# Hybrid encoder layer on eight cores: another order of transfers, queries, gates and first maxima in the own-token stage

### What does this kernel compute?

```python
h = _rmsnorm(x, norm1_w[l])
u = jnp.einsum('bld,de->ble', h, w_in[l])                      # 1024 -> 3328 columns
u_q, u_ff, u_fb, u_i, u_g, a_q, a_k, a_v = jnp.split(u, splits, axis=-1)
# recurrence group (4 heads of 128, chunks of 64 tokens)
q = jax.nn.silu(u_q)
f = lb + (1.0 - lb) * jax.nn.sigmoid(zf); k = (1.0 - lb) * jax.nn.sigmoid(-zf)
o = _rmsnorm(o_fwd + o_bwd, norm_w) * jax.nn.silu(u_g)
# attention group
q = _apply_rope(_rmsnorm(a_q, q_norm_w)); k = _apply_rope(_rmsnorm(a_k, k_norm_w))
p = jax.nn.softmax(q @ k.T * dh ** -0.5); o_att = _rmsnorm(p @ v, out_norm_w)
x = x + concat(o, o_att) @ w_out[l]
gate, up = split(_rmsnorm(x, norm2_w[l]) @ w_gate_up[l])
x = x + (silu(gate) * up) @ w_down[l]
return _rmsnorm(x, final_norm_w)
```

### What does the change do?

It changes the order of the engines' lists in the own-token stage. Weight transfers of FB0 + 1, Q0 and AQ0 are issued ahead of the stores that stood before them. ScalarE takes the forward logarithms before it rounds Q0; VectorE weights the forward keys before it copies slot 7's key tokens. The attention queries are computed tile by tile (both column halves of token tile 0, then of tile 1), squared on ScalarE, and tile 0 is normalised, rotated and split sooner. Silu replaces Sigmoid and a product on VectorE, for the recurrence's queries and the output gate. The gate's two token tiles have a bank each; its first column half runs in this stage, the second one in attention, between the turned queries and the first maxima, which now start before the recurrence's output products. Some small tiles share memory with others to make room.

```diff
+    def gate_bank(t):
+        return (ps_kv, ps_v[0])[t]
+
+    def silu_gate(act, t):
+        act.wait_ge(g_done, t + 1)
+        nc.scalar.activation(gate[:, t, :], gate_bank(t)[:, :], ACT.Silu, scale=own_rstd(t)).then_inc(g_ready, 1)
+
+    def gate_half(pe, half, t):
+
+        if half == 0:
+            if t == 0:
+                pe.wait_ge(masked, 1)
+            else:
+                pe.wait_ge(q_squared, 1)
+        wait_weights(pe, G0 + half)
...
+        last = split_products(nc, gate_bank(t)[:, half * HALF:(half + 1) * HALF], (lambda k: t_hi[:, k, toks], lambda k: t_lo[:, k, toks]),
+                              (lambda k: hi[:, k, :], lambda k: lo[:, k, :]), KD)
+        if half == 1:
+            last.then_inc(g_done, 1)
...
+            if j == SLOTS - 1:
+                for i in half_chunks(FB0 + 1):
+                    load_chunk(i)
             store_values(j)
         load_rope(SLOTS)
-        for i in half_chunks(FB0 + 1):
+        for i in half_chunks(Q0):
             load_chunk(i)
         store_keys(SLOTS - 1)
-        for n in (Q0, Q0 + 1):
+        for n in (Q0 + 1, AQ0):
             for i in half_chunks(n):
                 load_chunk(i)
         store_values(SLOTS)
-        for n in (AQ0, AQ0 + 1):
-            for i in half_chunks(n):
-                load_chunk(i)
+        for i in half_chunks(AQ0 + 1):
+            load_chunk(i)
         store_keys(SLOTS)
...
+        def silu_queries(pair):
+
+            act.wait_ge(q_z, pair + 1)
+            part = slice(2 * pair, 2 * pair + 2)
+            nc.scalar.activation(q[:, part, :], q[:, part, :], ACT.Silu).then_inc(q_ready, 1)
...
+        own_sigmoids(0, 0)
         round_half(FB0 + 1)
-        own_sigmoids(0, 0)
         own_sigmoids(0, 1)
+        own_logarithms(0)
         take_turned_keys(SLOTS - 1)
         round_half(Q0)
-        own_logarithms(0)
         own_exponentials(0)
...
-        round_half(AQ0)
         take_turned_keys(SLOTS)
         own_logarithms(1)
+        round_half(AQ0)
         round_half(AQ0 + 1)
         own_exponentials(1)
         for pair in range(2):
...
+            silu_queries(pair)
         take_own_keys(0)
         round_half(G0)
...
         own_gate_inputs(0, 0)
         own_gate_inputs(0, 1)
         remainders(FB0 + 1)
-        remainders(Q0)
         dve.wait_ge(r_const, 1)
         decays(0)
+        remainders(Q0)
+        keys_in(0)
         take_keys(SLOTS - 1)
-        keys_in(0)
         take_kv(SLOTS)
...
         own_gate_inputs(1, 1)
+        decays(1)
         remainders(AQ0)
-        decays(1)
+        remainders(AQ0 + 1)
         for pair in range(2):
...
+            query_inputs(pair)
         keys_in(1)
...
-        for t in range(OT):
-            dve.wait_ge(g_sig, t + 1)
-            nc.vector.scalar_tensor_tensor(out=gate[:, t, :], in0=ps_kv[:, :], scalar=own_rstd(t), in1=gate[:, t, :],
-                                           op0=ALU.mult, op1=ALU.mult).then_inc(g_ready, 1)
...
         turn_own_keys(0)
-        query_half(0)
+        query_tile(0)
         turn_own_keys(1)
...
         add(0)
-        query_half(1)
+        query_tile(1)
         add(1)
-        gate_of(0)
+        for t in range(OT):
+            gate_half(pe, 0, t)
         add(2)
-        gate_of(1)
...
-            output_states(pe, 1)
             turn_queries(0, 0)
-            turn_queries(0, 1)
-            output_scores(pe, 1, False)
+            gate_half(pe, 1, 0)
             pe.wait_ge(k_here, 16 * KVH)
             for d in range(2):
                 pe.wait_ge(done["joined"][d], NCH - 1)
             score_for_max(0)
-            for i, c in enumerate((2, 0, 3)):
+            gate_half(pe, 1, 1)
+            turn_queries(0, 1)
+            score_for_max(1)
+            for i, c in enumerate((1, 2, 0)):
                 output_states(pe, c)
-                score_for_max(2 * i + 1)
-                output_scores(pe, c, i == 2)
                 score_for_max(2 * i + 2)
-            for m in range(7, LEAD):
+                output_scores(pe, c, False)
+                score_for_max(2 * i + 3)
+            output_states(pe, 3)
+            output_scores(pe, 3, True)
+            for m in range(8, LEAD):
                 score_for_max(m)
             turn_queries(1, 0)
```

More of the change, by code:

```diff
@@ L198, in project_and_recur @@
     xT, gain = held(early, "xT", [P, KD, OWN]), held(early, "norm1_gain", [P, KD])
-    diag = [held(early, f"rstd_diagonal{t}", [P, P]) for t in range(OT)]
+    diag = [mem[f"rstd_diagonal{t}"] for t in range(OT)]
     sig_p, sig_n = held(early, "sig_p", [P, HG, OWN]), held(early, "sig_n", [P, HG, OWN])
     k_out, k_tok = mem["k_weighted"], mem["k_tokens"]
-    decay, ones = held(early, "log_decay", [P, HG, OWN + 1]), held(early, "scan_ones", [P, OWN + 1])
+    decay, ones = held(early, "log_decay", [P, HG, OWN + 1]), mem["scan_ones"]
     logits = held(early, "lb_logits_sb", [P, GATE_SETS + 2, 2, HG])
@@ L221, in project_and_recur, with per_head @@
     scores = [restart[:, d * OT * HG * CHUNK:(d + 1) * OT * HG * CHUNK].rearrange("p (t c) -> p t c", t=OT) for d in range(2)]
-    q_sq = flat(r_neg[0]).rearrange("p (t h c) -> p t h c", t=OT, c=DH)
+    q_sq = flat(q).rearrange("p (t h c) -> p t h c", t=OT, c=DH)
+    def per_head(t, first, width):
+        return flat(t)[:, first * AH * DH:first * AH * DH + AH * width].rearrange("p (h c) -> p h c", c=width)
+    q_prep0 = {**q_prep, "scaled": per_head(r_neg[1], 0, DH), "rotated": per_head(r_neg[1], 1, DH),
+               "work": [flat(r_neg[0])[:, w * AH * DH // 2:(w + 1) * AH * DH // 2].rearrange("p (h c) -> p h c", c=DH // 2) for w in range(4)]}
     recur.close()
@@ L254, in project_and_recur @@
     logs, cums, exps = sem("r_log_f_ready"), sem("r_cumulative_ready"), sem("r_exponentials_ready")
-    q_z, q_act, q_ready = sem("r_q_input"), sem("r_q_sigmoid"), sem("r_q_ready")
+    q_z, q_ready = sem("r_q_input"), sem("r_q_ready")
     k_in_ready, q_in_ready, spanned = sem("r_k_in_ready"), sem("r_q_in_ready"), sem("r_spans_ready")
@@ L261, in project_and_recur @@
     o_done = sem("r_o_done")
-    aq_ready, q_sums, q_rooted = sem("queries_ready"), sem("q_sums"), sem("q_rooted")
-    g_done, g_sig, g_ready = sem("g_done"), sem("g_sigmoid"), sem("g_ready")
+    aq_first, aq_ready = sem("first_queries_done"), sem("queries_ready")
+    q_squared, q_summed, q_rooted, q_inverted = sem("q_squared"), sem("q_summed"), sem("q_rooted"), sem("q_inverted")
+    g_done, g_ready = sem("g_done"), sem("g_ready")
     done = {"columns": (g_done, OT), "gate": g_ready, "keys": key_stored, "values": val_stored, "o": o_done, "own_values": (v_done, OT * (SLOTS + 1)),
-            "states": state_ready, "joined": joined, "queries": aq_ready, "output_banks": ps_t}
+            "states": state_ready, "joined": joined, "queries": q_squared, "query_roots": (q_inverted, OT), "output_banks": ps_t}
     FIRST_HALF, HALF_K = 2, 2 * CHUNK_K
@@ L365, in scaled_by_gain @@
         return eng.tensor_mul(x_of(j), x_of(j), gain[:, :].unsqueeze(2).to_broadcast([P, KD, OWN]))
+    def gate_bank(t):
[10 more added lines that the diff above has]
+        wait_weights(pe, G0 + half)
+        hi, lo = set_hi[(G0 + half) % BUFFERS], set_lo[(G0 + half) % BUFFERS]
+        t_hi, t_lo = hT[SLOTS % 2]
+        toks = slice(t * P, (t + 1) * P)
+        last = split_products(nc, gate_bank(t)[:, half * HALF:(half + 1) * HALF], (lambda k: t_hi[:, k, toks], lambda k: t_lo[:, k, toks]),
+                              (lambda k: hi[:, k, :], lambda k: lo[:, k, :]), KD)
+        if half == 1:
+            last.then_inc(g_done, 1)
     def own_rstd(t):
@@ L699, in scale_states, with take_queries, query_roots @@
                 last.then_inc(state_ready[d], 1)
+        def silu_queries(pair):
+            act.wait_ge(q_z, pair + 1)
+            part = slice(2 * pair, 2 * pair + 2)
+            nc.scalar.activation(q[:, part, :], q[:, part, :], ACT.Silu).then_inc(q_ready, 1)
+        def take_queries(t):
+            if t == 0:
+                act.wait_ge(aq_first, 1)
+            else:
+                act.wait_ge(own_done, after_unit(AQ0 + 1))
+            product = ps_v[t][:, :].rearrange("p (h c) -> p h c", c=DH)
+            nc.scalar.activation(queries[:, t, :, :], product, ACT.Copy, scale=own_rstd(t)).then_inc(aq_ready, 1)
+            act.wait_ge(q_in_ready, 2)
+            nc.scalar.activation(q_sq[:, t, :, :], product, ACT.Square, scale=own_rstd(t)).then_inc(q_squared, 1)
+        def query_roots(t):
+            act.wait_ge(q_summed, t + 1)
+            nc.scalar.activation(q_root[:, t, :], q_total[:, t, :], ACT.Sqrt, bias=eps[:, :], scale=1.0 / DH).then_inc(q_rooted, 1)
+        own_sigmoids(0, 0)
         round_half(FB0 + 1)
-        own_sigmoids(0, 0)
         own_sigmoids(0, 1)
+        own_logarithms(0)
         take_turned_keys(SLOTS - 1)
         round_half(Q0)
-        own_logarithms(0)
         own_exponentials(0)
@@ L719, in _ @@
         for pair in range(2):
```

(101 more changed lines are left out.)

### What did one profiled run look like?

One profiled execution on the slowest core, in us unless ns is written; L12 is line 12 of the kernel. 1 busy time (PEld: TensorE's weight loads), 2 busy tenths in 40 slices (PEclk: granted clock), 3 DMA queues, 4 the chain that ended last, 5 costly groups with the idle time before them and its releaser, 6 DMA issues.

```text
span 719.1 us, 10701 instructions; the slowest of 8 cores (705.3 to 719.1 us)
## 1 busy us (share of the span) xinstructions
PE 668.0 (93%) x4280; PEld 604.8 (84%) x4280; DVE 408.5 (57%) x586; ACT 388.1 (54%) x534; POOL 260.1 (36%) x151
## 2 busy tenths in 40 slices
PE   8878999999999999599786899999899999999995
PEld 7777899999999898499674688878699999999994
DVE  4548656375676682659726788854663333333334
ACT  5566646264857563567602688794463333333432
POOL 3226033045547273000046121110445555555550
PEclk9867888888999999799988699999999999999998
DMA  7971224052626313256332111106256665665621
GB/s 204 229 242 58 77 74 148 4 195 74 216 80 218 98 76 109 89 157 206 135 84 78 58 30 31 58 1 211 82 153 200 186 194 178 185 195 178 190 73 60
DMA packets 32849, 91.96 MB, mean 128 GB/s; under 512 B 6368, under 2 KB 12640, under 8 KB 31456
## 3 DMA queue, kind: packets, MB, share of 16 engines
q1 hardware_dynamic: 32800, 91.28, 40.8%
HBM read 85.99 MB, written 5.28 MB: 127 GB/s over the span
## 4 chain that ended last, share of the span: by engine, by line
PE 68%; DVE 14%; ACT 7%; DMA 6%; issue 3%; SPq 1%; POOL 1%; DVEq 0%; ACTq 0%
PE ps_gu L81 6%; PE ps_gu L83 6%; PE ps_gu L82 6%; PE ps_pv L1500 4%; PE ps_value L81 3%; PE ps_value L82 3%; PE ps_value L83 3%; PE ps_y L2074 3%; PE ps_y L2075 3%; PE ps_y L2076 3%; DVE log_decay L809 2%; PE ps_max L1478 2%; PE ps_gate L83 2%; PE ps_gate L82 2%; PE ps_gate L81 2%
## 5 line engine op out<-in xcount | busy, mean ns | idle before, releaser
L1896 POOL TENSOR_TENSOR gu_lo<-w_chunk,gu_hi 128x1024 fp32r<-128x1024 f32 x44 | 107.4, 2461 | 87.9 <-ACT gu_hi L1907 87.9
L81 PE MATMUL ps_gu<-hT_hi,gu_hi 128*128 128x256 f32 x352 | 99.7, 283 | 0.3 <-POOL gu_lo L1896 0.3
L83 PE MATMUL ps_gu<-hT_hi,gu_lo 128*128 128x256 f32 x352 | 99.5, 283 | 0.0
L82 PE MATMUL ps_gu<-hT_lo,gu_hi 128*128 128x256 f32 x352 | 98.7, 280 | 0.0
L81 PE MATMUL ps_gate<-hT_hi,w_half_hi 128*128 128x256 f32 x288 | 85.4, 297 | 4.3 <-DVE hT_lo L791 4.3
L82 PE MATMUL ps_gate<-hT_lo,w_half_hi 128*128 128x256 f32 x288 | 84.8, 294 | 0.0
L83 PE MATMUL ps_gate<-hT_hi,w_half_lo 128*128 128x256 f32 x288 | 84.7, 294 | 0.0
L473 POOL TENSOR_TENSOR w_half_lo<-w_raw,w_half_hi 128x1024 fp32r<-128x1024 f32 x18 | 45.5, 2547 | 84.7 <-ACT w_half_hi L551 84.7
L82 PEld LDWEIGHTS ps_gu<-hT_lo,gu_hi 128*128 128x128 f32 x352 | 66.9, 190 | 0.9
L81 PEld LDWEIGHTS ps_gu<-hT_hi,gu_hi 128*128 128x128 f32 x352 | 66.1, 188 | 1.7 <-issue 0.9
L83 PEld LDWEIGHTS ps_gu<-hT_hi,gu_lo 128*128 128x128 f32 x352 | 65.9, 187 | 0.0
(11 more groups left out here) (287 smaller groups left out, 1789.8 us busy)
## 6 DMA issues: line engine op xcount, KB each, us to landing
w_chunk<-in_w_gate_up SPq DMA_DIRECT2D x44, 512.0 KB, 4.6
w_raw<-in_w_halves SPq DMA_DIRECT2D x32, 512.0 KB, 7.0
w_chunk<-in_w_down SPq DMA_DIRECT2D x22, 512.0 KB, 3.6
x_row<-in_x_slots SPq DMA_DIRECT2D x16, 512.0 KB, 4.9
xT<-in_xT_slots SPq DMA_DIRECT2D x6, 1024.0 KB, 8.4
w_out_raw<-in_w_out SPq DMA_DIRECT2D x8, 512.0 KB, 3.7
v_split_scratch<-v_stage SPq DMA_DIRECT2D x8, 260.0 KB, 2.1
v_split<-v_split_scratch SPq DMA_DIRECT2D x1, 2080.0 KB, 17.0
```

What stands on the lines that cost most here:

```text
L81: nc.tensor.matmul(out, s_hi(k), m_hi(k), start=(k == 0), stop=False)
L82: nc.tensor.matmul(out, s_hi(k), m_lo(k), start=False, stop=False)
L83: last = nc.tensor.matmul(out, s_lo(k), m_hi(k), start=False, stop=(k == steps - 1))
L1896: nc.gpsimd.tensor_sub(lo, raw[i % RING][:, :], f32(hi)).then_inc(lo_pool, 1)
```

### How fast was the old version?

| what | value |
|---|---|
| median of 3 executions | 720.73 us (717.51 to 729.39) |
| the profiled execution | 721.07 us, span of its slowest core (core 6) 719.1 us |
| spans of the cores | 705.3 to 719.1 us |
| mean granted TensorE clock, core 6 | 0.926 of full speed |
| TensorE busy | 668.0 us (93%) |
| VectorE busy | 408.5 us (57%) |
| ScalarE busy | 388.1 us (54%) |
| GpSimd busy | 260.1 us (36%) |

### What happened to the run time?

Run time went down by 3.6%.

The changed kernel takes 697.14 us in the median of four executions (691.96 to 702.97), the kernel before 719.12 us beside it. It is 0.9637, 95% interval 0.9572 to 0.9701, which is 719.12 x (1 - 0.9637) = 26.1 us, interval 21.5 to 30.8 us. The profiled execution took 691.96 us (span of core 0: 690.2 us; cores 685.4 to 690.2 us).

The account below looks back on a forecast made before the run. The prediction took TensorE, by its work and three holes, to bound the stretch: 6 + 6.8 + 4 + 4 = 20.8 us, less 3 us for new waits, so 720.7 - 18 = 703 us, range 695 to 713.

Parts of the forecast that it names:

- three holes in TensorE's work: On the own-token stretch, TensorE waits 8.9 us for key tokens, 6.8 us for the gate's only bank, 7.3 us for maxima.
- first hole: TensorE's 8.9 us wait for the key tokens, of which about 6 us were expected back.
- one more VectorE step: Four products on VectorE, about 1.6 us, that come ahead of the copy of key tokens in the changed order.
- new waits: 3 us taken off: query halves' weights needed before first scores, their rounding ahead of the backward exponentials on ScalarE.
- clock term: Work behind the holes runs at full speed: 4 us in all, about 2 of them from the gate tile.
- Logarithms before the rounding: On ScalarE, logarithms go ahead of the rounding; with transfers issued ahead, about 6 of 8.9 us were expected back.
- The second hole: TensorE's wait for the gate's only bank goes whole, 6.8 us: two banks and no VectorE step between.
- Maxima: TensorE's six waits for maxima, 7.3 us: running maxima beside gate products fills perhaps 4 us.
- The feared way to 722 us: Reordered rounding waits for a weight buffer TensorE still reads; backward exponentials and keys come late, a hole of some 15 us.

### Why was the prediction right in its direction and too small?

The kernel became 26.1 us faster (ratio 0.9637, interval 0.9572 to 0.9701) where a gain of 18 us was forecast, from 720.7 to 703 us with a range of 695 to 713 us. The median of the changed kernel, 697.1 us, lies inside that range; the 720.7 us of before times the ratio is 694.6 us, just below it. The main cause is that three holes in TensorE's work, in the stretch between the own tokens and the start of attention, were closed or made smaller, and that the products behind them ran at full clock. TensorE's idle time there fell from 24.9 to 6.0 us on core 0, and nearly the same number of products took 106.9 instead of 113.5 us. Three parts of the change account for it, told apart by eight-core means of that stage (138.0 us before, 113.5 us after):

- **Weight transfers ahead of stores: about 11 us.** With this alone in the kernel before, the stage fell to 127.0 us and the wait of 9.4 us for key tokens was gone. With this alone taken out of the changed kernel, the wait came back (8.1 us on core 0) and the stage grew by 10.7 us. The stores wait for data that TensorE and ScalarE still make, the queue issues in order, and so the weights of Q0 were issued at 277.85 us in the kernel before and at 267.27 us in the changed one, on core 0. The Trainium skill, "DMA: Bandwidth & Descriptors", section "Anatomy of one DMA — SWDGE (gpsimd) path", which describes DMAs issued from GpSimd, says that a wait on a semaphore is held by the issuing sequencer before dispatch. The issue times on SyncE's queue here agree: loads that could go out at 267.27 us went out 10.6 us later, right behind a store that waited. With the transfers alone ahead, the forward logarithms start about 10 us sooner on core 0, counted from the own tokens' reciprocal root: 7.3 us of that come from these weights of Q0 and 2.7 us from those of FB0 + 1, which the change moved ahead as well.
- **A second bank for the gate: about 9 us.** This alone in the kernel before closed the hole of 6.8 us between the gate's two tiles, brought the clock of the stretch that it stands in (masked scores to first half maximum) from 0.86 to 1.00 on core 0, and shortened this stretch from 35.4 to 26.6 us.
- **First maxima beside gate and output products: about 4.7 us.** With the old order put back in the changed kernel the waits for maxima grew from 4.4 to 7.3 us, and the stage from 113.5 to 118.2 us. On core 0 that is 3.1 us of idle time and 1.6 us of slower products.

These add to 11.0 + 8.8 + 4.7 = 24.5 us, all that was measured in the stage, within the 1 us or so to which such means repeat. So little is left for what was not tried alone: the queries done tile by tile and prepared early, and one move that the lines of the change shown above leave out, the spreading of the own tokens' reciprocal roots on TensorE, which now comes before the last half of the forward gate products.

The steps that failed are two reserves that nothing in the run claimed, 3 us kept back in the first hole for one more VectorE step and 3 us for new waits, and a clock term that was 2.6 us too small.

Point by point, as the prediction had it:

- *The first hole gives back 6 of 8.9 us.* This term was too small. The hole went whole (8.9 us on the core that the prediction read, 9.4 us on core 0). The step that failed is the one that let the copy of key tokens come too late because one more VectorE step stands ahead of it. The scan on VectorE begins 14.6 us after the own tokens' reciprocal root instead of 30.0 us (275.44 against 290.25 us on core 0), and the copy ends at 285.1 us, ahead of the products that read it at 286.9 us. The copy even waits 0.67 us for TensorE's turned tokens, so the added step does not hold it up.
- *Logarithms before the rounding are part of the cure.* Wrong. With the old order of ScalarE and VectorE put back in the changed kernel the stage took 113.3 us, the same. ScalarE's 7.27 us of idle time came from a late transfer; once that lands early, it matters little what is rounded first.
- *The second hole goes whole, 6.8 us.* Right in size. The reason given was both the bank and the missing VectorE step. The bank does it: in the kernel before, Silu on ScalarE in place of Sigmoid and VectorE's product, still with one bank, left a wait of 4.7 us, with 0.50 of full clock behind it, and a ratio of 0.9982. ScalarE's own list then held the bank, by 2.44 us of state scaling, 1.28 us of table load and 0.69 us of activation. The Trainium skill, "ScalarE: Activation LUTs", section "What ACT_TABLE_LOAD costs", gives 1283 ns for the load and, with a drain, about 2.66 us for a whole switch. The trace agrees on the load with 1.28 us, but not on the whole: from the end of the scaling (344.02 us) to the start of the activation (345.34 us) are 1.3 us.
- *Maxima give 4 us of waits.* A little too large: on core 0 the wait fell from 7.3 to 4.4 us, by 2.9 us.
- *The clock gives 4 us.* Too small; on core 0, 6.6 us were measured as shorter busy time for nearly the same number of products. In the kernel before, the granted clock fell to the lower level, 1.2 GHz, with each hole (0.50 from 295 to 300 us behind the first hole, from 355 to 360 us in and behind the second). In the changed kernel it is 1.00 from 260.8 to 344.1 us. The Trainium skill, "TensorE: Matmul & The Clock Gate", section "What's actually happening", names two states of the clock, 1.2 and 2.4 GHz, set by how busy the engine was recently. The 5 us stretches of core 0 from 255 to 410 us fit that: most show 0.50 or 1.00, and the values between stand alone where the level changes.
- *Three us go to new waits, because both query halves' weights are needed before the first scores.* This did not happen. TensorE has no wait over 0.4 us from 260 to 340 us. The way from the second scan to the masked scores did grow from 15.7 to 18.0 us on core 0, but TensorE is busy for 17.65 of these 18.02 us. The feared way to 722 us, a late weight buffer and late backward keys, left no trace.

The sum with the measured terms for core 0 is 9.4 + 6.8 + 2.9 us of waits, less 0.2 us of small waits elsewhere, and 6.6 us of clock: 25.5 us. The forecast had 17.8 us because it gave the first hole 3.4 us too little and the clock 2.6 us, and took 3 us off for waits that did not come, against 1.1 us too much for maxima.

### What carries over to other kernels?

Put a load that the next stage needs ahead of a store that waits for data in the same in-order queue; this was the largest single gain here (11 us of stage time), needed no change on a compute engine, and the sign of it in a profile is an engine idle on a transfer whose issue stands right behind a store's. When a wait is for a PSUM bank, give the second tile a bank that is already free before speeding up the engine that reads it: the shorter reader saved 2 us, the bank 9 us. Count a closed hole in TensorE's work as the hole plus the slow products behind it (here 18.9 us of idle time brought 6.6 us more), and take nothing off for a later step until the time at which TensorE needs its result has been read.

### What did the runs show of the hardware that was not expected?

Shortening a hole from 6.8 to 4.7 us did not raise the clock behind it: it showed 0.50 in both. With the hole gone, by a second bank, it was 1.00 throughout. Here the gain was therefore not in proportion to the waiting saved: 2.1 us less waiting brought 2.0 us, and all 6.8 us brought 8.8 us in the same stretch.
